# Two trunk layers on one core: norms per token tile, turns between products, packed parameters

## What was changed

Four things change. Each norm is done by token tile: ScalarE squares half tiles, each tile has a mean and a root of its own, and aT is filled by tile; TensorE turns one tile (turn_tile) between products of the other: at the input projection, after out, at the gate, and the next layer's tile 0 before the last gate part. The small parameters are packed by the host into two arrays (by partition: gains, latents' norms, router weights; by feature, broadcast: rotary gains, biases, lambdas), loaded by three DMAs in place of the small ones. The values' columns z3 come last, between and after the products of the latents, with other ring slots and PSUM banks. The first scores are issued before the keys' turns.

```diff
-SLOTS = {"z0": ((0, 1), (5, 6)), "z1": ((2, 3), (7, 8)), "z2": ((4, 5), (0, 1)), "z3": ((6, 7), (2, 3)),
-         "uq": ((8,), (4,)), "ukv": ((0,), (5,)), "out0": ((1, 2), (6, 7)), "out1": ((3, 4), (0, 1)),
+SLOTS = {"z0": ((0, 1), (5, 6)), "z1": ((2, 3), (7, 8)), "z2": ((4, 5), (0, 1)), "uq": ((6,), (2,)),
+         "ukv": ((7,), (5,)), "z3": ((0, 1), (3, 4)), "out0": ((2, 3), (6, 7)), "out1": ((4, 5), (0, 1)),
          "proj": ((2,), (2,)), "gate0": ((0, 1), (0, 1)), "gate1": ((3, 4), (3, 4))}
...
-HT_BANK = (6, 7, 0, 1, 2, 3, 4, 5, 6, 7, 0, 1)
-S_BANK = (5, 6, 7, 0)
-T_BANK = (3, 4)
-O_BANK = (1, 2)
...
+HT_BANK = (4, 5, 2, 3, 4, 5, 2, 3, 6, 7, 0, 1)
+S_BANK = (4, 5, 6, 7)
+T_BANK = (2, 3)
+O_BANK = (0, 1)
...
+            def tile_roots(l, k):
+
+                for t in range(TT):
+                    root(rstd[:, t:t + 1], mstat[:, t:t + 1], 1, s_ms.at(l, TT * k + t + 1), s_rs)
+                    pool.wait_ge(*s_rs.at(l, TT * k + t + 1))
...
+            act.dma_start(per_part[:, :], by_part).then_inc(loaded["gain"], 16)
+            small = ROWS_ROPE + ROWS_DIFF + ROWS_BIAS
+            act.dma_start(per_feat[:, :], by_feat[0:small].partition_broadcast(P)).then_inc(loaded["small"], 16)
+            act.dma_start(vmf[:, 0:ROWS_LAM], by_feat[small:small + ROWS_LAM].partition_broadcast(P)).then_inc(
+                loaded["small"], 16)
+
+            def square(l, k, j):
+
+                t, c = j // 2, j % 2
+                if k == 0 and l == 0:
+                    act.wait_ge(loaded[f"x{t}"], 16)
+                elif k == 0:
+                    act.wait_ge(*s_fin.at(l - 1, j + 1))
+                else:
+                    act.wait_ge(*s_h.at(l, 4 * (k - 1) + j + 1))
+                at_ = slice(c * CB, (c + 1) * CB)
+                act.activation(actjunk[:, t, at_], h[:, t, at_], ACT.Square,
+                               accum_out=ssh[:, j:j + 1]).then_inc(s_sq.sem, 1)
...
+            def evac(l, n_, t):
+
+                act.wait_ge(*s_tr.at(l, 4 * n_ + 2 * t + 2))
+                for k in range(4, 8):
+                    ins = act.activation(aT[:, k, t * P:(t + 1) * P], PS[:, 2 * t + 1, (k % 4) * P:(k % 4 + 1) * P],
+                                         ACT.Copy, scale=g_in[:, l, n_, k:k + 1])
+                ins.then_inc(s_aTs.sem, 1)
...
-                    small_loads()
...
+                following = l + 1 < DEPTH
+                sigmoid(0)
+                sigmoid(1)
+                if following:
+                    square(l + 1, 0, 0)
+                    square(l + 1, 0, 1)
+                    norm_tile(l + 1, 0)
+                sigmoid(2)
+                if following:
+                    square(l + 1, 0, 2)
+                    evac(l + 1, 0, 0)
+                sigmoid(3)
+                if following:
+                    square(l + 1, 0, 3)
+                    evac(l + 1, 0, 1)
 
...
+            def mean(l, k, t):
+
+                dve.wait_ge(*s_sq.at(l, 4 * k + 2 * t + 1))
+                link(ts(mhalf[:, t:t + 1], ssh[:, 2 * t:2 * t + 1], 1.0 / D, EPS, ALU.mult, ALU.add))
+                dve.wait_ge(*s_sq.at(l, 4 * k + 2 * t + 2))
+                stt(out=mstat[:, t:t + 1], in0=ssh[:, 2 * t + 1:2 * t + 2], scalar=1.0 / D, in1=mhalf[:, t:t + 1],
+                    op0=ALU.mult, op1=ALU.add).then_inc(s_ms.sem, 1)
+
+            def norm_tile(l, k):
+                dve.wait_ge(*s_rs.at(l, TT * k + 2))
                 ts(hn[:, 1, :], h[:, 1, :], rstd[:, 1:2], None, ALU.mult).then_inc(s_hn1.sem, 1)
...
+            def evac(l, n_, t):
+
+                dve.wait_ge(*s_tr.at(l, 4 * n_ + 2 * t + 1))
+                g = g_in[:, l, n_, 0:4].unsqueeze(2).broadcast_to([P, 4, P])
+                tt(aT[:, 0:4, t * P:(t + 1) * P], bank(2 * t).rearrange("p (k t) -> p k t", k=4), g,
+                   ALU.mult).then_inc(s_aTv.sem, 1)
...
+                    evac(l, 1, t)
+
+                def add_out(j):
+
+                    dve.wait_ge(*s_out.at(l, j + 1))
+                    v = h[:, j // 2, (j % 2) * CB:(j % 2 + 1) * CB]
+                    tt(v, v, bank(4 + j), ALU.add).then_inc(s_h.sem, 1)
+
+                add_out(0)
+                add_out(1)
+                mean(l, 1, 0)
+                add_out(2)
+                evac(l, 2, 0)
+                add_out(3)
+                mean(l, 1, 1)
+                norm_tile(l, 1)
+                evac(l, 2, 1)
 
...
+                following = l + 1 < DEPTH
+                finish(0)
+                finish(1)
+                if following:
+                    mean(l + 1, 0, 0)
+                finish(2)
+                if following:
+                    evac(l + 1, 0, 0)
+                finish(3)
+                if following:
+                    mean(l + 1, 0, 1)
+                    norm_tile(l + 1, 0)
+                    evac(l + 1, 0, 1)
 
...
+            def turn_tile(l, n_, src, t):
+
+                if n_ == 1:
+                    pe.wait_ge(*s_oc.at(l))
+                else:
+                    pe.wait_ge(*(s_hn1 if t else s_hn0).at(l, (1, None, 2, 3)[n_]))
+                for k in range(KD):
+                    ins = tr(PS[:, 2 * t + k // 4, (k % 4) * P:(k % 4 + 1) * P], src[:, t, k::KD])
+                    if k % 4 == 3:
+                        ins.then_inc(s_tr.sem, 1)
+
+            def aT_ready(l, n_, t):
+                pe.wait_ge(*s_aTv.at(l, 2 * n_ + t + 1))
+                pe.wait_ge(*s_aTs.at(l, 2 * n_ + t + 1))
...
+                def projection(c, t, b):
                     n = SPLITS[c][1] - SPLITS[c][0]
-                    w = slots(item, KD, n)
-                    arrival(pe, item)
-                    for t in range(TT):
-                        for k in range(KD):
-                            ins = mm(PS[:, b + t, 0:n], aT[:, k, t * P:(t + 1) * P], w[:, k, :], start=(k == 0),
-                                     stop=(k == KD - 1))
-                    ins.then_inc(s_z.sem, 1)
-                    used()
+                    w = slots(ITEM[l, f"z{c}"], KD, n)
+                    for k in range(KD):
+                        ins = mm(PS[:, b, 0:n], aT[:, k, t * P:(t + 1) * P], w[:, k, :], start=(k == 0),
+                                 stop=(k == KD - 1))
+                    return ins
+
+                def queries(t, b):
+                    w = slots(ITEM[l, "uq"], 2, MH * MQK)
+                    for half in range(2):
+                        for k in range(2):
+                            ins = mm(PS[:, b + half, 0:4 * MQK], cqT[:, k, t * P:(t + 1) * P],
+                                     w[:, k, half * 4 * MQK:(half + 1) * 4 * MQK], start=(k == 0), stop=(k == 1))
+                    return ins
+
+                def keys_values(t, b):
+                    w = slots(ITEM[l, "ukv"], 2, CB)
+                    for half in range(2):
+                        ins = mm(PS[:, b + half, :], ckvT[:, t * P:(t + 1) * P], w[:, half, :], start=True, stop=True)
+                    return ins
+
+                for c, b in enumerate((4, 6, 0)):
                     if c == 2:
 
                         pe.wait_ge(*s_lat.at(l))
@@ -1395,45 +1507,48 @@
                                 tr(PS[:, 4, k * SEQ + t * P:k * SEQ + (t + 1) * P], lat[:, t, k:QR:2])
                             ins = tr(PS[:, 5, t * P:(t + 1) * P], lat[:, t, QR:QR + KVR])
...
+                    arrival(pe, ITEM[l, f"z{c}"])
+                    for t in range(TT):
+                        if c == 0:
+                            if t == 1:
+                                turn_tile(l, 0, hn, 1)
+                            aT_ready(l, 0, t)
+                        ins = projection(c, t, b + t)
+                    ins.then_inc(s_z.sem, 1)
+                    used()
+
...
-                    ins.then_inc(s_uq.sem, 1)
+                queries(0, 2).then_inc(s_uq.sem, 1)
+                queries(1, 4).then_inc(s_uq.sem, 1)
                 used()
...
+                arrival(pe, ITEM[l, "ukv"])
+                pe.wait_ge(*s_dq.at(l))
+                keys_values(0, 6).then_inc(s_ukv.sem, 1)
+                arrival(pe, ITEM[l, "z3"])
+                pe.wait_ge(*s_qr.at(l, 1))
+                pe.wait_ge(*s_qn.at(l, 1))
+                projection(3, 0, 2)
+                pe.wait_ge(*s_dk.at(l))
+                keys_values(1, 0).then_inc(s_ukv.sem, 1)
                 used()
...
+                projection(3, 1, 3).then_inc(s_z.sem, 1)
+                used()
...
+                for idx in range(8):
+                    head_turn(idx)
+                pe.wait_ge(*s_hTv.at(l, 3))
+                pe.wait_ge(*s_hTs.at(l, 3))
                 scores(0)
+                for idx in range(8, 12):
+                    head_turn(idx)
+                pe.wait_ge(*s_hTv.at(l, 5))
+                pe.wait_ge(*s_hTs.at(l, 5))
                 scores(2)
                 for m in range(0, 16, 2):
+                    if m == 0:
+                        pe.wait_ge(*s_hTv.at(l, 6))
```

(147 more changed lines are left out.)

287 lines of the change are left out of this document (97 added, 190 removed).

## The computation

```python
for i in range(2):
    a = rms_norm(h, attn_norm[i])                       # norm 0
    z = a @ w_in[i]                                     # 1024 x 1952
    c_q, c_kv, k_rope, dq, dk, dv = jnp.split(z, ...)   # 256,128,32,512,512,512
    o_mla = mla_group(...)       # rms_norm(c_q) @ w_uq, rms_norm(c_kv) @ w_ukv, 8 heads
    o_diff = diff_group(...)     # 4 heads of two softmax maps on dq, dk, dv
    h = h + jnp.concatenate([o_mla, o_diff], axis=-1) @ w_out[i]
    m = rms_norm(h, ffn_norm[i])                        # norm 1
    h = h + hierarchical_moe(m, ...)                    # 32 experts, 2 per token
    gate = sigmoid(rms_norm(h, ple_norm[i]) @ w_ple_gate[i])   # norm 2
    h = h + gate * (p[i] @ w_ple_proj[i])
```

## Baseline

| what | value |
|---|---|
| time, median of 3 | 970.85 us |
| the profiled execution, its own time | 969.96 us |
| its span | 968.1 us |
| mean granted TensorE clock, share of full | 0.936 |
| TensorE matmul busy | 848.0 us (88%) |
| VectorE, ScalarE, GpSimd busy | 314.9, 255.1, 63.3 us |
| DMA | 243.86 MB in 66098 packets, 14736 of them under 512 B |
| chain that ended last | PE 62%, DVE 9%, issue 7%, SPq 6%, DMA 6%, ACTq 4% |

### Its profile

How to read it: one execution, slowest core, us unless ns; L and a number is a source line. 1 busy time by engine, 2 the same in 40 slices (tenths; PEclk the granted TensorE clock), 3 DMA queues, 4 the chain that set the end, 5 groups by cost and what they waited for, 6 DMA issues and landing times.

```text
span 968.1 us, 13470 instructions
## 1 busy us (share of the span) xinstructions
PE 848.0 (88%) x4710; PEld 481.5 (50%) x4710; DVE 314.9 (33%) x833; ACT 255.1 (26%) x554; POOL 63.3 (7%) x61
## 2 busy tenths in 40 slices
PE   4958789569999999998969978785899999999888
PEld 3424774355555555443434457535655555554343
DVE  2055770362222222223112348314522222222222
ACT  3012440222232322222120046212222222322230
POOL 0053000200000000000031220001000000000000
PEclk9979889779999999998979989895899999999999
DMA  9650000758999999999052300019399999999911
GB/s 335 196 154 0 1 1 0 307 225 331 418 418 418 417 418 419 417 417 344 0 206 71 125 1 1 1 71 418 128 406 416 418 418 417 419 418 417 405 41 43
DMA packets 66098, 243.86 MB, mean 252 GB/s; under 512 B 14736, under 2 KB 17296, under 8 KB 49424
## 3 DMA queue, kind: packets, MB, share of 16 engines
q1 hardware_dynamic: 54896, 242.40, 62.5%
q10 hardware_dynamic: 11168, 1.02, 0.8%
HBM read 242.36 MB, written 1.05 MB: 251 GB/s over the span
## 4 chain that ended last, share of the span: by engine, by line
PE 62%; DVE 9%; issue 7%; SPq 6%; DMA 6%; ACTq 4%; ACT 3%; POOL 2%; DVEq 0%; POOLq 0%
PE PS L1577 18%; PE PS L1609 9%; PE PS L1385 7%; PE PS L1524 6%; PE PS L1621 5%; PE PS L1356 5%; DMA ring<-in_w_up 5%; SPq L531 4%; ACTq L707 4%; PE PS L1670 3%; PE PS L1559 2%; SPq L535 1%; POOL rsq L609 1%; PE PS L1536 1%; PE PS L1407 1%
## 5 line engine op out<-in xcount | busy, mean ns | idle before, releaser
L1577 PE MATMUL PS<-ring,aT 128*64 128x256 f32 x2048 | 236.2, 384 | 12.6 <-ACT aT L855 6.6
L1577 PEld LDWEIGHTS PS<-ring,aT 128*64 128x64 f32 x2048 | 148.4, 138 | 117.5 <-issue 47.7
L1609 PE MATMUL PS<-ring,ocat 128*64 128x512 f32 x512 | 127.2, 618 | 0.0
L1385 PE MATMUL PS<-ring,aT 128*128 128x512 f32 (+1 forms) x256 | 108.9, 584 | 3.1 <-DVE aT L970 1.3
L1301 DVE TENSOR_TENSOR ocat<-ocat,PS 128x128 f32<-128x128 f32 x64 | 18.4, 287 | 209.1 <-ACT ocat L870 206.0
L1621 PE MATMUL PS<-pdt,tok 64*128 64x512 f32 x512 | 77.0, 419 | 8.0 <-DVE tok L1313 8.0
L1385 PEld LDWEIGHTS PS<-ring,aT 128*128 128x128 f32 x256 | 49.1, 194 | 60.7 <-issue 59.0
L860 ACT ACTIVATE pdt<-PS,aT 128x512 fp32r<-128x512 f32 x64 | 44.0, 687 | 117.3 <-PE PS L1609 117.3
L866 ACT ACTIVATE ocat<-PS 128x256 f32<-128x256 f32 x64 | 24.6, 384 | 185.8 <-PE PS L1577 185.8
L1621 PEld LDWEIGHTS PS<-pdt,tok 64*128 64x128 f32 x512 | 43.6, 185 | 38.6 <-issue 23.1
L1670 PE MATMUL PS<-ring,aT 128*128 128x512 f32 x128 | 55.4, 593 | 3.0 <-DVE aT L970 3.0
(11 more groups left out here) (258 smaller groups left out, 787.5 us busy)
## 6 DMA issues: line engine op xcount, KB each, us to landing
ring<-in_w_gate SPq DMA_DIRECT2D x64, 1024.0 KB, 15.7
ring<-in_w_up SPq DMA_DIRECT2D x64, 1024.0 KB, 17.7
ring<-in_w_down SPq DMA_DIRECT2D x64, 1024.0 KB, 18.1
ring<-in_w_in SPq DMA_DIRECT2D x6, 2048.0 KB, 17.5
ring<-in_w_out SPq DMA_DIRECT2D x4, 2048.0 KB, 8.9
ring<-in_w_ple_gate SPq DMA_DIRECT2D x4, 2048.0 KB, 22.7
ring<-in_w_in SPq DMA_DIRECT2D x2, 1664.0 KB, 15.6
ring<-in_w_ple_proj SPq DMA_DIRECT2D x2, 1024.0 KB, 15.4
```

The costliest lines, as they stand in the source:

```text
L1385: ins = mm(PS[:, b + t, 0:n], aT[:, k, t * P:(t + 1) * P], w[:, k, :], start=(k == 0), stop=(k == KD - 1))
L1577: ins = mm(PS[half * BLK:(half + 1) * BLK, GU_BANK, 0:FF], xt[:, r % 2, k, :], w[half][:, k, :], start=(k == 0), stop=(k == KD - 1))
L1609: ins = mm(PS[half * BLK:(half + 1) * BLK, Y_BANK, :], hT[:, r % 2, k, :], w[:, k, half * CB:(half + 1) * CB], start=(k == 0), stop=(k == ...
```

## Forecast, written ahead of the run

Between the expert stages it took TensorE's order of work as the bound, with the experts bound by DMA. Its terms summed to -33.5 us, so 937 us, range 928 to 947, faster with 0.96.

## Timing with the edit

The kernel now needs 4.1% less time.

The kernel after takes 931.3 us (median of 4, 930.68 to 932.01) against 970.7 us before in the same series of timings (median of 4, 970.51 to 973.68). The ratio is 0.9587, 95% interval 0.9567 to 0.9608: faster by 4.1%. The profiled execution took 930.68 us with a span of 928.9 us, 39.2 us less than before.

What follows compares the result with a forecast made beforehand.

Steps and rivals of the forecast that it cites:

- The latents' wait in the first layer: First layer: TensorE's 10.54 us wait for the latents, behind ScalarE's small loads, goes with packed loads: -10.5 us.
- Between the layers: Gate product to next projection: turning and projecting tile 0 early leaves 1.3 of 7.8 us idle, and warm turns: -8 us.
- Out to the experts: After out's product: 4.12 us idle becomes about 3, half the turn and route product leave the chain: -2 per layer, -4.
- the gap ahead of out: The 1.44 us idle ahead of out goes in both layers; with the gate product's idle time, -6 us.
- The gap ahead of the gate product: The 1.48 us idle ahead of the gate product goes in both layers; with the idle time ahead of out, -6 us.
- The heads: Ahead of the heads' turns 4.46 us of waiting go, but values' columns wait for rotated queries: -2.5 per layer, -5 us.
- The start: Kernel start: tile 0 comes earlier, but the packed parameters are in the way of the first weights: 0 us.
- The gain passes through the experts: Experts, DMA share 1.02: gains ahead of the first expert product move the end while DMA queues have idle time, some 8 us.
- The danger named: Eleven inserted turns and two layers' values' columns stall 3 us each: 39 us come back, about 976 us; slower 0.02.
- warm turns: Between the layers: the turns, 3.7 us before, run warm, with 1.3 us of idle left; part of the -8 us.

Runs made afterwards that it cites:

- turns together: The kernel after, with both tiles' turns back in front of each product, norms still by tile: 951.14 us, ratio 0.9773; repeated on another chip 945.58 us, ratio 0.9718.

## Afterwards

### Why the prediction was right, and which of its terms were mis-sized

The time, forecast at 937 us within 928 to 947, was measured at 931.3 us (ratio 0.9587, 0.9567 to 0.9608). The main cause: TensorE, which takes its work in order and bounds most of the time outside the experts, stands idle far less ahead of the latents, the heads and the norms' turns. 28.0 us of its idle time went (120.1 to 92.1 us). The same 4710 matmul records also took 11.2 us less (848.0 to 836.8 us), at a mean granted clock of 0.953 against 0.936. By ratios on 970.7 us, the whole is 40.1 us:

| part | how measured | us |
|---|---|---|
| turns of one tile between the other's products | put back together: 951.14 and, repeated, 945.58 us | 12.7 to 18.1 |
| packed parameters | alone on the kernel before: 961.55 us | 8.5 |
| values' columns late, first scores early | put back: 939.64 us | 8.0 |
| norms by tile and half tile, by themselves | the remainder, not run alone | 5.5 to 10.9 |

Each of these is uncertain by some 3 to 7 us, as the intervals of the ratios go (packing alone: 5.7 to 11.3), and the first is what is left after the 2.2 us that the split start costs. The parts differ in kind. Packing and the heads' part take away waits. For the turns between products the two profiles with turns together have only 3.2 and 3.5 us more idle time than the kernel after, but 16.7 and 7.9 us more busy time: most of their worth is the clock. The norms by tile took away waits: with turns together, the idle time from the turns ahead of out to the position products and from the gate product to the next projection was 7.3 us less than before (34.8 to 27.5 us), which fits the remainder.

Point by point:

- **The latents' wait in the first layer, forecast -10.5 us.** Right in mechanism. Before, ScalarE's queue issued 32 small loads (not some forty) from 15.1 to 54.2 us and VectorE waited for the last. With packing alone TensorE's wait fell from 10.54 to 0.26 us and the kernel gained 8.5 us (5.7 to 11.3), so 10.5 is not excluded. In the profile some of the wait was lost again: the projection started at 17.05 instead of 16.41 us and took 41.47 instead of 39.62, for a reason that stays open. The Trainium skill, in Perfetto Trace Analysis, DMA Optimizations, says that small transfers carry a significant overhead each and advises batching them. The traces agree: the 32 loads held ScalarE's queue for 39.1 us, the three packed ones for 1.5 us (1.22 to 2.73), with 704 packets instead of 11168 for the same 1.0 MB.
- **Between the layers, forecast -8.** Right: from the gate product's start to the next projection's start 39.24 us became 29.86, and the split projection gave back 0.9, so -8.5. The idle time there fell from 7.85 to 0.38 us, and the 1.3 us that the forecast left over stand ahead of the projection's second part (1.32).
- **Out to the experts, forecast -4 for the norm and -3 for the gap ahead of out.** The sum is right, the split over the layers is not. From the turns ahead of out to the position products the first layer went from 53.09 to 51.46 us (-1.6), the second from 54.90 to 49.75 (-5.2). Idle time fell by 3.0 and 1.7 us. In the first layer TensorE's busy time rose by 1.4, in the second it fell by 3.4: the route product had mostly run at the upper clock in the first layer before (4.47 us for 32 instructions, 7.01 in the second layer), and so had little to win. A step that the forecast left out took some back: the wait for VectorE's routing behind the route product grew from 7.22 and 6.10 us to 8.09.
- **The gap ahead of the gate product, forecast -1.5 per layer.** Mis-sized in the second layer. From the last combine to the gate product 13.71 us became 11.03 and 13.63 became 9.38. In each, 1.48 us are the wait that was forecast, and about 0.9 is the turn of the second tile, which only moved into the gate product's stretch: in the last layer that stretch grew by 0.9 (32.20 to 33.13 us), in the first it is in the 29.86 above. What the forecast left out is the clock, 0.87 to 1.00 in the second layer there (0.88 to 0.85 in the first).
- **The heads, forecast -2.5 per layer.** Right in that a new wait appears ahead of the values' columns (2.05 us) and that it is smaller than what goes, too small as a sum: 8.0 us by putting that part back, against 5. The term counted only 4.46 us less the new wait. In the traces with and without that part, from the projection's start to the turns ahead of out, idle time differs by 4.0 and 3.0 us in the two layers, as the first scores wait less too; these waits make up 6.9 of the 8.4 us between the two traces there. The clock behind the wait is the smaller part and goes both ways. Before, sixteen turns right behind the wait took 3.65 us, with a clock of 0.78 and 0.73 over some 11 us; after, they took 1.91 us and the first layer stayed at 1.00, but the second fell to 0.66 from 551 to 561 us. So busy time is 2.8 us less in the first layer and 1.3 more in the second. Windows of the kernel before, from the turns behind that wait on (the last numbers are the granted clock, the DMA share and GB/s):

```profile
98.88:110.00 11.12, 8.98 (x67) 8.18 (x67) 6.94 (x21) 4.62 (x13) 0.00 (x0) 0.78 0.01 1
572.34:583.00 10.66, 8.92 (x64) 8.31 (x64) 6.07 (x16) 4.96 (x10) 0.00 (x0) 0.73 0.00 0
```

- **The start, forecast 0.** Wrong in detail: the split start costs time. The first weights set the projection's start (16.39 us after a wait of 3.78), so turning tile 1 later hid nothing. With that one turn put in front, the latents' turn came 2.1 us earlier and the kernel took 927.5 us.
- **The gain passes through the experts.** Right: the stretch from first expert product to last combine kept its length in the first layer (232.1 to 232.2 us). In the second it lost 2.1 us that the forecast did not have.
- **The danger named, that turns between products and the values' columns stall TensorE by 3 us each.** It came only in small part: the values' columns wait 2.05 us in each layer and the second tile's turn for the route product 1.31; between the layers and at the gates the inserted turns show no wait for a norm.

The number is somewhat better than its terms. The latents' 10.5 against 8.5 and the start's 0 against 2.2 lost were too favourable by about 4 us, which offset half of what the heads, the gate's gap and the second layer's experts brought beyond their terms.

What the forecast lacked in the gate's, the out product's and, in smaller part, the heads' term is the clock: it priced waits by their length, and spoke of the clock only as "warm turns". Filling waits of 2.25 and 3.41 us with useless matmuls, in the kernel with turns together, shows the clock's part apart from the wait: 945.58 to 940.06 us in one series (ratios 0.9718 and 0.9653, whose intervals just meet), with the first layer's route product at 5.19 instead of 7.01 us. How much of the 11.2 us comes from the change is less sure: two profiles of the kernel with turns together differ by 8.8 us in busy time (853.5 and 844.7), on two chips.

### What to carry to other kernels

Where TensorE bounds a stage, price a wait as its own length plus what the products behind it lose at the lower clock: here 11.2 us beside 28.0 us of idle time, in one profile of each kernel. Turn one half of the tokens between products of the other half, but not where the first weights are awaited anyway, since there the split only adds a turn and a copy. Where a product is moved behind others, count every wait that moves with it and not only the longest. Many small parameter loads on a compute engine's queue can hold a whole stage, as the 32 here did; look for them in the chain of waits, and pack them.

### What the runs showed of the hardware beyond what was expected

- TensorE's clock fell to the lower level after waits of little more than 1 us. In the kernel after, the first attention products ran at 1.00 of the full 2.4 GHz in the first layer, and in the second at a mean of 0.66, partly at the lower level of 1.2 GHz, behind waits of 1.20 and 0.42 us that the first layer did not have (0.24 there). All five profiles of kernels with the values' columns late show the same, 1.00 in the first layer and 0.66 in the second, over the 10 us from the first softmax turn. From that turn to the turns ahead of out the attention took 31.3 us in one layer (95.46 to 126.78) and 34.9 us in the other (551.02 to 585.96). That the wait alone decides it is not shown: behind a wait of 1.72 us the products at 123.51 in the first layer kept their 0.39 us each, while behind the same wait at 581.92 in the second the later ones took 0.63. Windows of the kernel after, both layers:

```profile
96.00:106.00 10.00, 8.92 (x81) 7.84 (x81) 8.94 (x34) 7.04 (x28) 0.00 (x0) 1.00 0.00 0
...
551.00:561.00 10.00, 9.56 (x63) 8.44 (x64) 5.44 (x19) 5.58 (x21) 0.00 (x0) 0.66 0.01 2
```

- One and the same kernel gets another clock from execution to execution. With turns together, on one chip, the mean granted clock was 0.948 in an execution of 942.0 us and 0.935 to 0.938 in three of 950.5 to 953.4 us. In its two profiles, on two chips, the projection behind the layers' border took 28.45 and 27.29 us, and the second layer's out product 29.90 and 27.70 us. The Trainium skill, in TensorE: Matmul & The Clock Gate, Part 1, says that activity releases the throttle and that the number of slow matmuls varies from run to run of the same kernel. The traces agree with both: the route product took 5.19 us behind filled waits and 7.01 where they stayed empty, and the out product differed by 2.2 us from one execution to the other. A part worth some microseconds of TensorE time therefore needs more than one series of timings to size it.
